# Product with w_out moved out of the mixer into a stage shared with the second norm

### What is the reference?

```python
def layer(x, ...):
    h = rms_norm(x, ln1)
    proj = h @ w_in
    ...
    ao = rms_norm(ao.reshape(B, L, AT_WIDTH), attn_norm)
    do, conv_new, s_new = deltanet_group(dqkv, dz, db, da, conv_prefix, s0, conv_w, a_log, dt_bias, dn_norm)
    x = x + jnp.concatenate([ao, do], axis=-1) @ w_out
    x = x + peer(rms_norm(x, ln2), peer_wq, peer_keys, peer_u, peer_v)
    return x, k_new, v_new, conv_new, s_new
```

### What does the change do?

The mixer no longer has `finish`. It stores `cat`, in two alternating buffers, to memory, tile by tile. A new stage, `output_and_norm`, takes the place of the second norm: it loads `w_out` in eight row blocks, multiplies them by the gains of the two mixers' norms, splits them into high and low parts, and then for each tile transposes `cat`, splits it, multiplies in three passes (48 products of 512 columns), adds `x`, stores the sum, normalises it and transposes and splits the result. The router's second weight split goes from the second norm to the beginning of routing. In the projection the weights of block cb + 2 are requested ahead of the seventh store of block cb; before, they were requested after the ninth.

```diff
+            def load_weights(cb):
+                start, w = COL_BLOCKS[cb]
+                sp.wait_ge(w_high, cb)
+                sp.wait_ge(w_low, cb)
+                sp.dma_start(w_raw[:, :, 0:w], w_view[:, :, start:start + w]).then_inc(w_loaded, 16)
+            load_weights(1)
             for cb in range(blocks):
-                if cb + 1 < blocks:
-                    start, w = COL_BLOCKS[cb + 1]
-                    sp.wait_ge(w_high, cb + 1)
-                    sp.wait_ge(w_low, cb + 1)
-                    sp.dma_start(w_raw[:, :, 0:w], w_view[:, :, start:start + w]).then_inc(w_loaded, 16)
                 for t, (n, there) in enumerate(units(cb)):
+                    if t == 6 and cb + 2 < blocks:
+                        load_weights(cb + 2)
                     if cb < len(TOK_BLOCKS):
                         sp.wait_ge(copied, cb * NT + t + 1)
                     else:
...
+def output_and_norm(nc, I, cat_tile, x_tile, x2_tile, keep, hi, lo, router, beside, first_query, ahead, spare, ident_d,
+                    eps_d):
...
+            return ctx.enter_context(nc.semaphore(f"op_{name}"))
+        w_hi = sb("w_hi", [P, KD, D], F32R)
+        w_tail = sb("w_tail", [P, 2, D], F32R)
+
+        def by_row(a):
+            return a.rearrange("p j k n -> p (j k n)").rearrange("p (k n) -> p k n", n=D)
+        raw_rows, high_rows, low_rows = (by_row(a[:, :, :, :]) for a in (ahead.u_raw, ahead.u_hi, ahead.u_lo))
+        w_lo = [high_rows[:, 0, :], high_rows[:, 1, :], low_rows[:, 0, :], low_rows[:, 1, :],
+                *(a[:, 1, :, :].rearrange("p k n -> p (k n)") for a in (router.w_hi, router.w_lo)),
+                w_tail[:, 0, :], w_tail[:, 1, :]]
+        gain_w = sb("gain_w", [P, KD])
+        rows_sb = sb("rows", [P, 3, D])
+        cat_hi, cat_lo = sb("cat_hi", [P, 2, KD, P], F32R), sb("cat_lo", [P, 2, KD, P], F32R)
...
+        turned_p = ctx.enter_context(nc.psum_tensor("op_turned", [P, 2, KD, P], F32))
+        total = router.qp[:, 1:3, :]
...
+                    if t - 3 in keep:
+                        sp.wait_ge(kept, kept_by(t - 3))
+                sp.dma_start(rows_sb[0:rows_of(t), t % 3, :], cat_tile(t)).then_inc(rows_loaded[t % 3], 16)
+
+            def load_x(t):
+                if t >= 2:
+                    sp.wait_ge(x2_stored[t % 2], 16 * (t // 2))
+                    on(sp, dve_done, f"scaled{t - 2}")
+                sp.dma_start(x[t % 2][0:rows_of(t), :], x_tile(t)).then_inc(x_loaded[t % 2], 16)
+            sp.dma_start(ident[:, :], ident_d).then_inc(ident_loaded, 16)
+            load_rows(0)
+            sp.dma_start(gain_w[:, 0:H_DN], I["attn_norm"]).then_inc(consts, 16)
+            with nc.allow_non_contiguous_dma("one number to a partition"):
+                for h in range(H_DN):
+                    sp.dma_start(gain_w[:, H_DN + h:H_DN + h + 1], I["dn_norm"]).then_inc(consts, 16)
+                sp.dma_start(eps[:, :], eps_d).then_inc(consts, 16)
+            for k in range(KD):
+                if k >= 4:
+                    sp.wait_ge(w_low, k - 3)
+                sp.dma_start(w_raw[k % 4], I["w_out"][k * P:(k + 1) * P, :]).then_inc(w_loaded[k % 4], 16)
+                if k == 3:
+                    load_rows(1)
+                    sp.dma_start(gain_sb, I["ln2"].to_broadcast([P, D])).then_inc(consts, 16)
+                    load_x(0)
+            sp.wait_ge(w_low, KD)
+            load_rows(2)
+            load_x(1)
+            for t in range(NT):
+                on(sp, dve_done, f"sumb{t}")
+                sp.dma_start(x2_tile(t), x[t % 2][0:rows_of(t), :]).then_inc(x2_stored[t % 2], 16)
+                if t in keep:
+                    on(sp, dve_done, f"scaled{t}")
+                    sp.dma_start(keep[t], rows_sb[0:rows_of(t), t % 3, :]).then_inc(kept, 16)
+                if t + 2 < NT:
+                    load_x(t + 2)
+                if t + 3 < NT:
+                    load_rows(t + 3)
+            for par in range(2):
+                sp.wait_ge(x2_stored[par], 16 * ((NT + 1 - par) // 2))
+            sp.wait_ge(kept, kept_by(NT))
+
...
+                n = rows_of(t)
+                act.wait_ge(turned, t + 1)
+                if t >= 2:
+                    act.wait_ge(summed, 2 * (t - 1))
+                step(f"turn{t}", cat_hi[:, t % 2, :, 0:n], turned_p[:, 0, :, 0:n], ACT.Copy)
+
...
+            def norm(t):
...
+                step(f"log{t}", stat[0:n, 1, t:t + 1], stat[0:n, 0, t:t + 1], ACT.Ln, bias=eps[0:n, :], scale=1.0 / D)
...
+                step(f"rstd{t}", stat[0:n, 2, t:t + 1], stat[0:n, 1, t:t + 1], ACT.Exp, scale=-0.5)
...
+                n = rows_of(t)
+                act.wait_ge(normed, t + 1)
...
+            for k in range(KD):
+                weights(k)
+            for t in range(NT):
+                if t:
+                    norm(t - 1)
...
+            def weights(k):
+                dve.wait_ge(w_high, k + 1)
+                nc.vector.scalar_tensor_tensor(w_lo[k], w_raw[k % 4], gain_w[:, k:k + 1],
+                                               w_hi[:, k, :].bitcast(F32), ALU.mult, ALU.subtract).then_inc(w_low, 1)
+
...
+            def add(t, half):
+                n, cols = rows_of(t), slice(half * 512, half * 512 + 512)
+                if half == 0:
+                    dve.wait_ge(x_loaded[t % 2], 16 * (t // 2 + 1))
+                dve.wait_ge(summed, 2 * t + half + 1)
+                step(f"sum{'ab'[half]}{t}", nc.vector.tensor_tensor(x[t % 2][0:n, cols], x[t % 2][0:n, cols],
+                                                                    total[0:n, half, :], ALU.add))
+
+            def scaled(t):
+                n = rows_of(t)
+                on(dve, act_done, f"rstd{t}")
+                step(f"scaled{t}", nc.vector.scalar_tensor_tensor(rows_sb[0:n, t % 3, :], x[t % 2][0:n, :],
+                                                                  stat[0:n, 2, t:t + 1], gain_sb[0:n, :],
+                                                                  ALU.mult, ALU.mult))
...
+                step(f"low{t}", nc.vector.tensor_tensor(lo(t, n), turned_p[:, 1, :, 0:n], hi(t, n).bitcast(F32),
+                                                        ALU.subtract))
+            turn(0)
+            dve.wait_ge(consts, 16 * (H_DN + 3))
+            for k in range(KD):
+                weights(k)
+            for t in range(NT):
+                if t:
+                    add(t - 1, 1)
+                    scaled(t - 1)
+                add(t, 0)
+                if t + 1 < NT:
+                    turn(t + 1)
+                if t:
+                    low(t - 1)
+            add(NT - 1, 1)
...
+        def _(pe):
+            def turn(t):
+                n = rows_of(t)
+                pe.wait_ge(rows_loaded[t % 3], 16 * (t // 3 + 1))
+                if t:
+                    on(pe, dve_done, f"turn{t - 1}")
+                for k in range(KD):
+                    last = nc.tensor.transpose(turned_p[:, 0, k, 0:n], rows_sb[0:n, t % 3, k * P:(k + 1) * P],
+                                               ident[0:n, 0:n])
+                last.then_inc(turned, 1)
+
+            def norm(t):
+                n = rows_of(t)
+                on(pe, dve_done, f"scaled{t}")
+                if t:
+                    on(pe, dve_done, f"low{t - 1}")
+                for k in range(KD):
+                    last = nc.tensor.transpose(turned_p[:, 1, k, 0:n], rows_sb[0:n, t % 3, k * P:(k + 1) * P],
+                                               ident[0:n, 0:n])
+                last.then_inc(normed, 1)
+
+            def product(t, half):
+                n, cols = rows_of(t), slice(half * 512, half * 512 + 512)
+                if half == 0:
+                    on(pe, dve_done, f"turn{t}")
+                if t:
+                    on(pe, dve_done, f"sum{'ab'[half]}{t - 1}")
+                m = 0
+                for k in range(KD):
+                    if t == 0 and half == 0:
+                        pe.wait_ge(w_low, k + 1)
+                    for a, b in ((cat_hi, w_hi[:, k, cols]), (cat_lo, w_hi[:, k, cols]), (cat_hi, w_lo[k][:, cols])):
+                        last = nc.tensor.matmul(total[0:n, half, :], a[:, t % 2, k, 0:n], b, start=(m == 0),
+                                                stop=(m == 3 * KD - 1))
+                        m += 1
+                last.then_inc(summed, 1)
+            pe.wait_ge(ident_loaded, 16)
+            turn(0)
+            for t in range(NT):
+                product(t, 0)
+                if t + 1 < NT:
+                    turn(t + 1)
+                if t:
+                    norm(t - 1)
+                product(t, 1)
+                first_query(pe, t, lambda done: on(pe, dve_done, f"low{done}"))
+            norm(NT - 1)
+
+
 RCHUNKS = ((0, DBASE), (DBASE, DTOK), (SEQ, DEC))
 
 
...
+            self.split(pool, 0)
         return beside
+
+    def split(self, pool, p):
+
+        pool.wait_ge(self.w_first, 32)
```

(111 more changed lines are left out.)

136 lines of the change are left out of this document (100 added, 36 removed).

### What did one profiled run look like?

How to read it: one execution, slowest core, us unless ns; L and a number is a source line. 1 busy time by engine, 2 the same in 40 slices (tenths; PEclk the granted TensorE clock), 3 DMA queues, 4 the chain that set the end, 5 groups by cost and what they waited for, 6 DMA issues and landing times. The chain is left out here.

```text
span 3620.5 us, 47153 instructions
## 1 busy us (share of the span) xinstructions
PE 3199.6 (88%) x17102; PEld 2447.5 (68%) x17102; DVE 2507.9 (69%) x5559; ACT 1146.0 (32%) x2326; POOL 1819.3 (50%) x1357
## 2 busy tenths in 40 slices
PE   6999688999985989396999999999999999999998
PEld 5999667777774877385666666666666666666665
DVE  3106556655643799996778787777778787778876
ACT  3113223333323111195233333333333333333331
POOL 1000000000001254296888888888888888888884
PEclk8999789999997988698999999999999999999999
DMA  5222311111113100088999999999999999999997
GB/s 149 90 89 92 136 33 47 42 36 47 33 39 115 33 24 24 23 238 262 414 412 415 416 409 416 412 414 411 414 415 416 411 406 397 406 404 411 411 418 298
DMA packets 319056, 912.13 MB, mean 252 GB/s; under 512 B 29072, under 2 KB 127480, under 8 KB 302336
## 3 DMA queue, kind: packets, MB, share of 16 engines
q0 software_dynamic: 168144, 612.43, 42.5%
q1 hardware_dynamic: 150704, 297.00, 22.7%
HBM read 846.55 MB, written 63.95 MB: 251 GB/s over the span
## 5 line engine op out<-in xcount | busy, mean ns | idle before, releaser
L1216 POOL DMA_INDIRECT ex_row_v<-in_v_rows,eid x576 | 769.3, 1336 | 194.5 <-issue 172.2
L1210 POOL DMA_INDIRECT ex_row_u<-in_u_rows,eid x570 | 764.3, 1341 | 185.2 <-issue 172.0
L1284 DVE CUSTOM_DVE_ANT_0 ex_row_u<-ex_row_u,ex_h2n 128x1024 f32<-128x1024 f32 x576 | 703.8, 1222 | 130.7 <-DMA ex_row_u<-in_u_rows,eid 129.9
L1397 PE MATMUL ex_psum_v<-ex_a_hi,ex_v_hi 128*128 128x512 f32 x1024 | 428.9, 419 | 71.6 <-DVE ex_y L1330 68.4
L1381 PE MATMUL ex_psum_u<-h2d_hi,ex_u_hi 128*128 128x512 f32 x1024 | 408.4, 399 | 5.2 <-PEq L902 5.2
L1397 PE MATMUL ex_psum_v<-ex_a_hi,ex_v_lo 128*128 128x512 f32 x1024 | 404.8, 395 | 0.0
L1397 PE MATMUL ex_psum_v<-ex_a_lo,ex_v_hi 128*128 128x512 f32 x1024 | 402.8, 393 | 0.0
L1381 PE MATMUL ex_psum_u<-h2d_lo,ex_u_hi 128*128 128x512 f32 x1024 | 400.2, 391 | 0.0
L1381 PE MATMUL ex_psum_u<-h2d_hi,ex_u_lo 128*128 128x512 f32 x1024 | 399.8, 390 | 0.0
L475 POOL DMA_DIRECT2D rt_w_raw<-in_wq x2 | 1.1, 540 | 706.3 <-POOLq L1613 706.3
L1397 PEld LDWEIGHTS ex_psum_v<-ex_a_hi,ex_v_hi 128*128 128x128 f32 x1024 | 193.2, 189 | 237.1 <-DVE ex_y L1330 132.7
(11 more groups left out here) (324 smaller groups left out, 5780.4 us busy)
## 6 DMA issues: line engine op xcount, KB each, us to landing
ex_u_raw<-in_u SPq DMA_DIRECT2D x64, 1024.0 KB, 7.8
ex_v_raw<-in_v SPq DMA_DIRECT2D x64, 1024.0 KB, 7.9
gates<-gt_out SPq DMA_DIRECT2D x8, 4096.0 KB, 16.5
ex_gate<-gates SPq DMA_DIRECT2D x64, 512.0 KB
ex_row_u<-in_u_rows,eid POOLq DMA_INDIRECT x576, 10.4
ex_row_v<-in_v_rows,eid POOLq DMA_INDIRECT x576, 10.4
proj<-pj_out SPq DMA_DIRECT2D x36, 206.0 KB, 2.5
rt_w_raw<-in_wq SPq DMA_DIRECT2D x14, 512.0 KB, 3.5
```

Of the source, the lines that this page charges most:

```text
L1210: nc.gpsimd.indirect_dma_start(row_u[:, f % UR, :], None, u_rows, bass.IndirectOffsetOnAxis(eid[:, f:f + 1], 0)).then_inc(u_row[f % UR], 16)
L1216: nc.gpsimd.indirect_dma_start(row_v[:, f % VR, :], None, v_rows, bass.IndirectOffsetOnAxis(eid[:, f:f + 1], 0)).then_inc(v_row[f % VR], 16)
L1284: nc.vector.tensor_tensor_reduce(row_u[:, f % UR, :], row_u[:, f % UR, :], h2n[:, n % 2, :], 1.0, 0.0, ALU.mult, ALU.add, dots[:, k % DR, ...
L1397: last = nc.tensor.matmul(psum_v[:, i % VB, :], a[:, j, d * P:(d + 1) * P], b[:, (s - 1) % 2, j, :], start=(m == 0), stop=(m == 3 * JG - 1))
```

### What were the times without the change?

| what | before |
| --- | --- |
| median of three runs | 3632.52 us |
| the profiled execution: its time | 3622.33 us |
| the profiled execution: its span | 3620.5 us |
| PE (matrix products) busy | 3199.6 us, 88% |
| DVE (vector engine) busy | 2507.9 us, 69% |
| ACT busy | 1146.0 us, 32% |
| POOL busy | 1819.3 us, 50% |
| granted clock of TensorE, mean | 0.952 of full speed |

### What happened to the run time?

The kernel needs nearly the same time, 0.28% more.

The changed kernel takes 3642.43 us (median of 20 runs), the kernel before, run beside it, 3630.65 us (median of 20). The ratio is 1.0028, 95% interval 1.0017 to 1.0040: slower by 10 to 12 us. The forecast was 3598 us.

The account below looks back on a forecast made before the run. The prediction took TensorE's fixed-order work to set the mixer's pace (busy 65.5 of 70 us). The mixer's side at -140 us and the new stage at +105 made about -35, so 3598 us, range 3572 to 3624.

Parts of the forecast that it names:

- the mixer's loop gives back 118 us: Mixer loop, eight tiles: removing w_out products and cat transposes gives back about 118 of 141 us.
- new gaps: Mixer loop: the recurrence's chain would leave some new waits, so not all 141 us come back.
- The way in which it would end slower: Mixer and new stage: TensorE-VectorE chain holds tiles, new stage waits; 3671 us; slower by over 0.3% had chance 0.07.
- the 60 of this way: Mixer loop, in the slower outcome: only about 60 of the 118 us come out.
- a new stage of 175 us: New stage, in the slower outcome: transposes, norm and products wait for each other, so it takes 175 us.
- The end of the mixer gives back 19 us: Mixer's end: the last tile's product, some 16.4 us alone there, goes away; the end gives back 19 us.
- The first tile gains 3 us since w_out is no longer loaded there: Mixer's first tiles: loads no longer share queues with 4 MB of w_out, about 3 us gained.
- The new stage takes 159 us, 105 more than the second norm's 54: New stage: products 99 us, transposes 22, plus first query, w_out's load and split, last norm; 159 us, +105.
- The estimate of 0.23 us for a product of 512 columns: New stage: 432 products at 0.23 us each with overlap, 0.26 at most, making 99 us.
- Norm and sums did hide behind the products, as said: New stage: norm and sums were to hide behind the products; only the last tile's norm adds 8 us.
- The projection's earlier request brings next to nothing: Projection: requesting weights earlier should bring next to nothing, since TensorE hardly waits there for weights.
- The sum: Whole kernel: -140 us on the mixer's side, +105 in the new stage, about -35 us, 3598 us.

### Why was the prediction wrong?

**Step that failed: the mixer's loop gives back 118 us.** It gave back 82.6. For one full tile (75.0 us before, 65.0 after): the product took 15.2 us of TensorE, the transposes 1.1, the wait ahead of them 1.0, in all 17.3 us. Of that, 3.0 were lost again to waits (3.59 - 1.54 and 0.93), and 3.7 to the slow clock (0.08 of 65 us less 0.02 of 75 us). That leaves 10.6, near the 10.0 measured. The sum allowed for the waits, as "new gaps", but took every matrix product at its duration of before. The profile's clock column had shown the price of even the short wait (0.57 behind it), and the sum did not ask what a longer wait at the same place would do to it. With all three waits filled the loop gave back 107.9 us (from 588.1 to 480.2), so 25 of the 35 missing microseconds came back with the clock.

The Trainium skill's page "TensorE: Matmul & The Clock Gate", in the section on the HAM clock gate, says that the throttled state is the default and that activity releases the throttle. The trace agrees: 0.50 in the 8 us behind the wait, 1.00 again once TensorE had been busy.

**The way in which it would end slower: only half of the gain comes out of the loop because the chain between TensorE and VectorE holds the tiles.** Its direction was right: the loop gave back 82.6 us, less than the 118 forecast though more than the 60 of this way. Its reason was not. The waits it named exist, but by themselves they took 3.0 us a tile, and the slow clock behind them 3.7. The other half of it, a new stage of 175 us, did not come.

**The end of the mixer gives back 19 us.** It gave 20.9: right.

**The first tile gains 3 us since w_out is no longer loaded there.** It lost 2.6 us (94.9 and not 92.4 from the first load to the first `cat`), so the load of w_out was not what it waited for. TensorE's clock is at 0.50 for some 50 us of that stretch in both kernels. With the extra products the stretch took 91.4 to 91.8 us, but with the projection's five small loads put back, and no extra products, 92.3: what the 2.6 us are is open.

**The new stage takes 159 us, 105 more than the second norm's 54.** It took 162.8 us, 109.7 more than before: right within 5%. The estimate of 0.23 us for a product of 512 columns came from a duration under overlap (0.26 at most), and the starts in the trace are 0.23 us apart. Only the 24 products of the first half tile, right behind 28 us in which TensorE did next to nothing, start mostly 0.43 us apart; by these numbers that is an estimated 4 us, most of what the stage took too long. Norm and sums did hide behind the products, as said.

**The projection's earlier request brings next to nothing.** True of the request: with it undone the mixer began at 427.0 us, between the 425.5 and 429.8 with it. But the projection lost 7 to 12 us for a reason that the prediction, which put this stage at nothing, did not look at. The change dropped five small loads of gains from a queue; two broadcast loads behind them in that queue so started 2 to 3 us sooner and met more of the load of the second block's weights (some 820 to 850 of its 1024 pieces had begun by then, and not 990), which was split from 90 to 94 us on and not from 78. With the five loads put back, unused, it was 78.6 us again and the mixer began at 417.7 us. The kernel's time moved by only 2 us in that run, within its noise, so these microseconds are shown in the trace alone. The Trainium skill's page "Trainium Kernel Development and Optimization" says in "Key Constraints" that the transfers issued by the different engines all run on the same 16 DMA engines and interleave. The trace agrees: the broadcasts are in one queue and the weights in another, and the weights were split 27 to 32 us after their request and not 15 to 16.

**The sum.** By the two traces: +7.2 +2.6 -82.6 -20.9 +109.7 = +16.0 us up to routing, against about +10 to 14 us in the measured times and -35 forecast, a miss of 51 us by the traces. The two causes account for most of it: about 28 us by the clock in the mixer and about 10 us by the loads. They were not tried together in one kernel. The rest lies in the loop, which with the waits filled still gave back 10 us less than forecast, and in the new stage's 5. The stretch from routing to the end, 2446 us in the one profile of before and 2457 to 2465 in six of the changed kernel and its variants, was not explained; the measured times leave no room for a loss of that size.

### What carries over to other kernels?

Work that is taken off an engine is worth its duration only where something else is ready to stand in its place; look in the timeline at what comes right before and behind it, and price the wait that is left together with the clock behind it, read from the granted clock in pieces of a few microseconds. Where a wait of TensorE can't be avoided, filling it, with useful work if there is any, can pay: here useless work in three waits was worth 30 us. And a list of small loads that a change drops moves every load behind it in its queue: look for whom those then meet.

### What did the runs show of the hardware?

- A wait of little more than a microsecond can go before a fall of the clock, and need not. With the first wait of a tile filled, a wait of 1.31 us at the fifth step was followed by 0.71 and 0.87 in the next two pieces of 4 us; one of 1.20 us in the same tile was not followed by a fall. With extra products in these two waits too, the clock stayed at 1.00.
- What a wait costs in clock is not fixed: behind waits of 4.34 and 4.33 us at the same place, with the same instructions, the clock was back after some 6 us in one execution and some 16 in another, and the tile took 53.9 and 58.3 us.
- Four extra products of 512 columns in 32-bit floats for each tile, 35 us in all, whose result nobody reads, made the kernel 13 us faster, and six and a half for each tile made it 30 us faster.
- Two broadcast loads that started 2 to 3 us earlier in another queue delayed the landing of 1.6 MB of weights from 78 to 90 us or more. A piece of 4096 bytes of the broadcasts took 1.5 to 2.2 us in the mean, one of 1648 bytes of the weights about 0.08 us.
